# Two token tiles share more of the channel mixer's first pass, with fp32 weight pieces staged in the token mixer's buffers and another tile's rotary projections moved forward

**Profile.** The page is one execution under the profiler, slowest core; times in us unless marked ns, Lnnn a source line. Parts: engine busy times, 40 slices in busy tenths (PEclk is TensorE's granted clock), DMA queues, the critical chain, the costliest instruction groups (busy, mean ns, idle before and its releaser), DMA issues.

```text
span 3153.1 us, 45342 instructions; the slowest of 8 cores (3140.9 to 3153.1 us)
## 1 busy us (share of the span) xinstructions
PE 3030.4 (96%) x14816; PEld 1398.3 (44%) x14816; DVE 1369.4 (43%) x2957; ACT 1153.3 (37%) x1878; POOL 1114.0 (35%) x1103
## 2 busy tenths in 40 slices
PE   4999989899999999999999999999999999999998
PEld 1444434444444444444444444444444444444443
DVE  4736214615536163451625536164451625527133
ACT  3573645223333333343333333333333333332241
POOL 2444214514425153341514425153341524425140
PEclk8999989999999999999999999999999999999999
DMA  9897799677767777677686767777667676776565
GB/s 246 242 255 212 247 283 258 203 219 204 210 194 207 218 217 203 190 210 204 213 228 196 205 201 215 216 224 204 184 211 210 211 225 194 207 198 201 180 188 157
DMA packets 489654, 669.19 MB, mean 212 GB/s; under 512 B 336720, under 2 KB 361424, under 8 KB 469968
## 3 DMA queue, kind: packets, MB, share of 16 engines
q1 hardware_dynamic: 480976, 662.10, 72.1%
q0 software_dynamic: 8448, 4.20, 1.1%
HBM read 529.88 MB, written 60.82 MB: 187 GB/s over the span
## 4 chain that ended last, share of the span: by engine, by line
PE 86%; DVE 5%; issue 3%; DMA 2%; ACT 1%; SPq 1%; POOL 1%; DVEq 0%; POOLq 0%; ACTq 0%
PE psF L545 54%; PE psM L545 32%; DVE rsc L525 3%; SPq L513 1%; DMA ringM<-mw 1%; ACT xsb L519 1%; DMA ringF<-fw 1%; DMA xb<-x 0%; POOL st L525 0%; DVE st L789 0%; POOL xb L525 0%; DVE xb L536 0%; ACT ug L519 0%; ACT ringF L637 0%; DVE PT L525 0%
## 5 line engine op out<-in xcount | busy, mean ns | idle before, releaser
L545 PE MATMUL psF<-A,ringF 128*128 128x512 bf16 x4160 | 933.4, 381 | 31.7 <-DMA ringF<-fw 18.6
L545 PE MATMUL psM<-ringM,A 128*128 128x512 bf16 x3904 | 892.8, 380 | 7.3 <-DMA A<-yb 2.4
L545 PE MATMUL psF<-ringF,hT 128*128 128x512 bf16 x4096 | 892.1, 380 | 4.3 <-DMA ringF<-fw 4.1
L525 POOL TENSOR_TENSOR st<-st,mhalf 128x1 f32<-128x1 f32 (+1 forms) x384 | 251.0, 654 | 1150.1 <-DVE st L532 1120.6
L545 PEld LDWEIGHTS psF<-A,ringF 128*128 128x128 bf16 x4160 | 406.5, 98 | 517.4 <-issue 45.6
L545 PEld LDWEIGHTS psF<-ringF,hT 128*128 128x128 bf16 x4096 | 400.8, 98 | 487.8 <-issue 9.0
L545 PEld LDWEIGHTS psM<-ringM,A 128*128 128x128 bf16 x3904 | 378.3, 98 | 456.6 <-issue 19.0
L519 ACT ACTIVATE fsc<-psF 128x512 f32<-128x512 f32 x516 | 301.7, 591 | 415.5 <-PE psF L545 404.2
L525 POOL TENSOR_TENSOR hT<-fsc 128x512 bf16<-128x512 f32 x256 | 272.3, 1064 | 388.4 <-ACT fsc L519 375.6
L519 ACT ACTIVATE xsb<-xb 128x1024 bf16<-128x1024 f32 x200 | 210.0, 1050 | 479.6 <-DVE xb L525 438.3
L525 DVE TENSOR_TENSOR hT<-fsc 128x512 bf16<-128x512 f32 x256 | 218.2, 853 | 356.6 <-ACT fsc L519 356.0
(11 more groups left out here) (99 smaller groups left out, 1844.3 us busy)
## 6 DMA issues: line engine op xcount, KB each, us to landing
ringF<-fw SPq DMA_DIRECT2D x466, 512.0 KB, 4.5
ringM<-mw SPq DMA_DIRECT2D x142, 1024.0 KB, 6.7
xb<-x SPq DMA_DIRECT2D x64, 512.0 KB, 7.3
out<-xb SPq DMA_DIRECT2D x64, 512.0 KB, 5.6
xst<-x SPq DMA_DIRECT2D x56, 512.0 KB, 5.5
fw<-ringF SPq DMA_DIRECT2D x32, 512.0 KB, 6.7
pp<-w_ff SPq DMA_DIRECT2D x18, 512.0 KB, 7.5
wple<-w_ff SPq DMA_DIRECT2D x17, 512.0 KB, 8.2
```

The costliest lines, as they stand in the source:

```text
L525: self.S.add(eng, lambda e: e.tensor_tensor(out=_ap(out), in0=_ap(in0), in1=_ap(in1), op=op), reads=reads, writes=writes, dur=dur, after=a ...
L545: last = e.matmul(o, l, r, start=s0, stop=s1)
```

**Timings so far.**

| what | before |
|---|---|
| time, median of 3 runs | 3160.37 us (lowest 3158.46) |
| profiled execution | 3154.83 us, span 3153.1 us on the slowest core |
| spans of the 8 cores | 3140.9 to 3153.1 us, granted clock 0.989 to 0.992 |
| busy share of TensorE, VectorE, ScalarE, GpSimd | 96%, 43%, 37%, 35% |
| chain that ended last | TensorE 86%, VectorE 5%, issue 3%, DMA 2% |
| matmuls | 14816, 3030.4 us busy |
| DMA | 669.19 MB, mean 212 GB/s |
| matmuls, channel mixer, w_ff1 and w_ff2 | 933.4 us and 892.1 us busy |

**Computes.**

```python
h = rmsnorm(x, g_mix)
q, k, v, g, u, sv = split(h @ w_in)              # 1024 -> 6 x 512
r = chunk_retention(rotary(q), rotary(k) * 128 ** -0.5, v)
y_ret = silu(g) * (layernorm(r) * ret_norm_g)
y_sg = spatial_gating(gelu(u), gelu(sv), w_s, b_s, sg_norm_g)
x = x + concat(y_ret, y_sg) @ w_out              # 1024 -> 1024
x = x + square(relu(rmsnorm(x, g_ffn) @ w_ff1)) @ w_ff2   # 1024 -> 4096 -> 1024
x = x + sigmoid(rmsnorm(x, g_ple) @ w_ple_gate) * (p @ w_ple)
return rmsnorm(x, g_final)
```

**Change tried.** Tiles 0 and 1 share all 16 units of w_ff1. Of the second half of the w_ff2 units, those of the first output half are used by tile 0 and read again from the scratch for tile 1; those of the second output half are used by both. These pieces, and those of the gate, are staged in a new pool of five buffers that lies in the token mixer's memory (`qk`, `v`, `svn`, `ktok`), as soon as the operations of tile 2 that read it are done. Tile 3's first norm and its q and k projections with the rotary step (`ropes`) are recorded ahead of tile 2's output projection; its v projection (`values`) comes behind. Tile 2's input loads count as bulk transfers.

```diff
-PAIR = 14
+        self.stg["stgC"] = [flat(self.qk[:, 0:4, :]), flat(self.qk[:, 4:8, :]), flat(self.v[:, :, :]),
+                            flat(self.svn[:, :, :]),
+                            self.ktok[:, :, :, :].rearrange("p h b d -> p (h b d)").bitcast(F32)]
+        S.pool("stgC", 5, True)
...
     def unit(...)
-                     bulk=True)
+                     bulk=True, after=self.ctx_ops if name == "stgC" else ())
...
     def mixer1(self, tiles, P, stages=None, pre=None):
+        self.ropes(tiles, P, stages, pre)
+        self.values(tiles, P, stages)
...
     def mixer2(...)
-                    self.load_x(t, b)
+                    self.load_x(t, b, t == 2)
...
     def ffn_pair(self, A, P):
+        C = ("stgC",)
...
-    def ffn_rest(self, t, A, n0, P, stages=None):
-        sl = list(range(16 * t, 16 * t + 16))
-        for n in range(n0, 16):
-            s, keys = self.unit("F", n, stages)
-            for f2 in range(2):
-                self.ff1(2 * n + f2, s, keys, f2, A, sl[2 * (n - 8) + f2], P)
+        for n in range(8, 16):
+            self.ff1_pair(n, A, P)
+        keys = self.ctx.qkk + self.ctx.ktk + self.ctx.vk + self.ctx.svk
+        self.ctx_ops = sum((self.S.readers[k] for k in keys), [])
         for dh in range(2):
-            self.ff2_stream(t, dh, 4, 8, sl, P, stages)
+            units = [self.unit("F", 20 + dh * 8 + g, C) for g in range(4)]
+            self.ff2(0, units, dh, sl[0], P)
+            if dh:
+                self.ff2(1, units, dh, sl[1], (1, 1))
+        gates = [self.unit("M", 8, C, late=150), self.unit("M", 9, C, late=150)]
+        self.late_weights()
+        A3 = self.norm1(3, False)
+        self.load_rot(3, self.ctx)
+        self.stage_over("stgC", keys)
+        self.ff2_stream(1, 0, 4, 8, sl[1], (1, 1))
+        return gates, A3
...
     def record(self):
-        self.ffn_pair([A0, A1], (0, 1))
-        for n in range(8, PAIR):
-            self.ff1_pair(n, [A0, A1], (0, 1))
-        self.ffn_rest(0, A0, PAIR, (0, 1), STAGES)
-        early = None
-        for t in range(1, NT):
+        gates, A3 = self.ffn_pair([A0, A1], (0, 1))
+        Ag = self.gate_norm(0)
+        self.gate(0, Ag, (1, 0), gates)
+        self.ropes([(3, self.ctx, A3)], (1, 0))
+        A1 = self.mixer2([(2, An)], (1, 0))[0]
+        for t in range(2, NT):
...
-            Ag = early or self.gate_norm(t - 1)
-            early = None
-            self.gate(t - 1, Ag, (t, 0), STAGES if t == 1 else None)
-            if t > 1 and not last:
+            Ag = self.gate_norm(t - 1)
+            if t == 2:
+                An = A3
+                self.values([(3, self.ctx, A3)], (t, 0))
+            self.gate(t - 1, Ag, (t, 0))
+            if t > 2 and not last:
                 self.mixer1([(t + 1, self.ctx, An)], (t, 0))
+            if not last:
                 self.mixer1b([(t + 1, self.ctx, An)], (t, 0))
-            if t == 1:
-                self.ffn_rest(1, A1, PAIR, (1, 1))
-                early = self.gate_norm(1)
-            else:
-                self.ffn(t, A1, (t, 1))
+            self.ffn(t, A1, (t, 1))
```

More of the change, by code:

```diff
@@ L493, in declare @@
                     "stgH": [flat(hT[:, 4 * i:4 * i + 4, :]) for i in range(1, 3)]}
-        self.stg_casts = {"stg": [], "stgH": [], "xst": []}
+        self.stg["stgC"] = [flat(self.qk[:, 0:4, :]), flat(self.qk[:, 4:8, :]), flat(self.v[:, :, :]),
+                            flat(self.svn[:, :, :]),
+                            self.ktok[:, :, :, :].rearrange("p h b d -> p (h b d)").bitcast(F32)]
+        self.stg_casts = {"stg": [], "stgH": [], "stgC": [], "xst": []}
+        self.ctx_ops = []
         S.pool("stg", 3, True)
         S.pool("stgH", 2, True)
+        S.pool("stgC", 5, True)
         S.pool("ringX", 2, True)
@@ L507, in declare, with dma @@
                         ("psF", self.psF), ("fsc", self.fsc))
-    def dma(self, eng, out, in_, reads, writes, key, nbytes, transpose=False, bulk=False, late=0):
+    def dma(self, eng, out, in_, reads, writes, key, nbytes, transpose=False, bulk=False, late=0, after=()):
         def fn(e):
@@ L515, in dma @@
         return self.S.add(eng, fn, reads=reads, writes=writes, dma=key, dur=nbytes / 285e3,
-                          lat=1.3 if transpose else 0.5, bulk=bulk, late=late)
+                          lat=1.3 if transpose else 0.5, bulk=bulk, late=late, after=after)
     def act(self, out, in_, func, reads, writes, n=512, reserve=(), after=(), **kw):
@@ L599, in weight_src, with unit @@
                 for q in range(2)]
-    def unit(self, ring, n, stages=None, pool=None, after=()):
+    def unit(self, ring, n, stages=None, pool=None, after=(), late=150):
         parts = 4 if ring == "M" else 2
@@ L626, in unit @@
         self.dma("sp", dr, dst, keys, [("scr", ring, n)], ("ws", s.pool, s), nb, bulk=True,
-                 late=150 if ring == "M" else LATE_F)
+                 late=late if ring == "M" else LATE_F)
         return s, keys
@@ L718, in mixer1, with ropes @@
     def mixer1(self, tiles, P, stages=None, pre=None):
-        S, psM = self.S, self.psM
+        self.ropes(tiles, P, stages, pre)
+        self.values(tiles, P, stages)
+    def ropes(self, tiles, P, stages=None, pre=None):
         for u in range(2):
@@ L727, in mixer1, with values @@
                     self.ktokens(c)
+    def values(self, tiles, P, stages=None):
         s, keys = self.unit("M", 2, stages)
@@ L980, in gate_norm, with gate @@
         return A
-    def gate(self, t, A, P, stages=None, units=None):
+    def gate(self, t, A, P, units=None):
         S, psM = self.S, self.psM
[L984 to L987, removed]
         self.load_p(t)
@@ L1008, in gate @@
                     self.final(t, b)
-        return units
     def final(self, t, b):
```

**Effect.** The kernel now needs 0.68% less time.

| | before | after |
|---|---|---|
| time, median | 3162.93 us | 3145.01 us |
| ratio, 95% interval | 1 | 0.9932, 0.992 to 0.9945 (21.5 us less) |
| median of the cores' spans, two dies | 3146.8 and 3152.4 us | 3125.1 and 3128.5 us |
| DMA, matmuls | 669.19 MB, 14816 | 666.04 MB, 14816 |
| TensorE idle from 400 to 640 us, mean of the 8 cores | 31.1 us | 12.6 us |

In some executions of either kernel one die runs at a lower clock; ratios leave these out, medians do not. The idle is 240 us less the mean busy time of TensorE over the cores. From 240 to 400 us it is the same in both (busy 159.4 and 159.1 us).

What follows compares the result with a forecast made beforehand. TensorE was taken to bound the kernel, with about 37 us of idle and clock loss from 400 to 600 us. With 10 to 17 us staying, 20 to 27 us are saved, likeliest 22: 3138 us, range 3122 to 3160.

Steps and rivals of the forecast that it cites:

- TensorE bounds the kernel: Over the last 2353 us TensorE idles only 32 us, and the change leaves the number of matmuls alone.
- only the stretch around 400 to 600 us can give: Only where the last fp32 weight pieces are loaded, cast and written back, from 400 to 600 us, can time be saved.
- 37 us of idle and clock loss: Five disturbed 20 us windows from 400 to 600 us: 28.7 us TensorE idle plus 8.8 us lost to lower clock.
- 10 to 17 would stay: Of the 37 us, 10 to 17 us remain through gate units, tile 3's input and the tile 0 to 2 handover.
- forecast saving of 22 us: Likeliest saving within an expected 20 to 27 us, all from the stretch from 400 to 600 us.
- units that no longer serve one tile: Freshly staged weight units serving tile 0 alone fall from ten (34 us work, 50 us transfers) to four; twelve serve both.
- 10 us of re-reads: Six re-reads of weight units, 3 MB, go away and free 10 us of transfers.
- the chain of store, load and projection: Store of tile 0, load of tile 2, mixer's output projection: an order crowded into the same stretch, counted among what is left.
- 300 GB/s: Rough transfer rate near full DMA share, giving about 5 us for a fresh unit's 1.5 MB.
- five more staging buffers let loads run ahead: Between 400 and 600 us, five added staging buffers allow earlier weight loads; no separate size given.
- tile 3's projections would be filler: Tile 3's rotary projections, 64 matmuls or 14 us, fill TensorE's waits in the stretch from 400 to 600 us.
- The way to the other side: Gate units, tile 3's earlier input and re-reads queue on one DMA issuer; ring waits return, some 10 us more: 3170 us.

**Why the prediction was right in its time and only in part in its cause.**

**The main cause.** The change saves 21.5 us of 3163 us (ratio 0.9932). Most of it is idle of TensorE from 400 to 640 us, 31.1 us down to 12.6 us (mean of the 8 cores); in the same stretch the granted clock rises from 0.94 to 0.98. Two things are needed together for some 14 us of it: two tiles sharing more weight units, and fp32 pieces staged outside the memory of `wple`, `gfin` and `pp`, the tensors that the gate of a tile (and the final norm) needs. Sharing alone left the time where it was (3162 to 3166 us beside 3164 to 3172 us), staging alone cost 0.28%, the two together gave 0.9954. With four new buffers instead of five the ratio was 0.9955. What matters is that the three tensors come free early: with five new buffers and these three held back the ratio was 0.9995; which of them counts most was not tried. With the two parts together the gate of tile 0 starts at 443 us on the mean of the cores, where it starts at 464 us with the sharing alone. So 59 matmuls of tile 1's w_ff2 stay behind the gate and fill the time in which tile 0 is stored and tile 2 loaded. With the sharing alone none stays and TensorE waits 18.0 us for tile 2's input, with the three tensors held back 8 stay and it waits 17.7 us, and with the two parts together it waits 5.3 us. The rest, 5 to 7 us by ratios whose intervals overlap, goes with tile 3's early projections.

**That TensorE bounds the kernel, and that only the stretch around 400 to 600 us can give: right.** The matmuls are the same 14816, and the last 2300 us idle 30 us as before (32 us).

**That 37 us of idle and clock loss stood there, of which 10 to 17 would stay: right to about a microsecond.** On the profiled core 12.9 us of idle stayed. By the undisturbed 94 matmuls in 20 us, the two windows at a clock of 0.83 lost 2.9 + 2.2 = 5.0 us more, together 17.9 us, just above the range. The forecast saving of 22 us met 21.5 us, in part by luck: the 10 to 17 us were not summed from the parts of the change, and one of the parts works otherwise than it was told.

**That the saving comes from units that no longer serve one tile (10 us of re-reads, fewer transfers per matmul): needed, but this step failed as the cause.** The sum compared bytes with matmuls over the whole stretch. With sharing alone the bytes did go (669.19 to 666.04 MB), and the wait for the weight ring fell from 22.7 to 13.2 us, but the wait for tile 2's input rose from 0.6 to 18.0 us. The 72 matmuls of tile 1 that had filled the way from tile 0's gate to tile 2's output projection were now shared or done ahead of the gate, and the gate itself came right behind the cast into `wple`, a buffer still busy with staging. So the idle only moved. The prediction named the chain of store, load and projection, but as something that would merely stay. Its 300 GB/s was also high: from 400 to 520 us the cores moved 274 GB/s before and 277 GB/s after.

**That five more staging buffers let loads run ahead: right in effect, wrong in mechanism.** The fp32 pieces did not run ahead: with sharing and the new buffers the gate's pieces are asked for from 422 to 436 us, with sharing alone from 414 to 435 us. The end of an overlay of memory gave the time. The Trainium skill, "DMA: Bandwidth & Descriptors", section "Rules for kernel authors", says to issue a DMA early, compute, and wait for it late. The runs agree for the held tensors: with the second w_ple piece asked for at 386 us the ratio is 0.9954, at 451 us with the same buffers 0.9995. They do so only together with the sharing: with staging alone that piece was asked for at 380 us and the kernel was slower.

**That tile 3's projections would be filler: right, and smaller than their 14 us.** Without them one wait of 12.5 us stands ahead of tile 2's output projection and the idle is 21.0 instead of 12.6 us. In time that is about 5 us (0.9948 and 0.9932, intervals overlapping), so the exact share stays open.

**The way to the other side,** ring waits that return behind the gate's units (3170 us), did not come in the change, but it is what the change does without the sharing: a ring wait of 17.8 us, a ratio of 1.0027, and 3173 to 3176 us.

**What to carry to other kernels.**

When a buffer lends its memory to staging, its own load cannot start before the last piece is cast; look in the trace for the consumer that begins right behind that load, before counting buffers or bytes. Work that fills a wait is a resource: moving it forward removes one wait and can open the next, so follow the serial chain (here gate, store, load, projection) and count the work that is left to fill it (here 72, 0, 59 and 8 matmuls with waits of 0.6, 18.0, 5.3 and 17.7 us). Where a change has several parts, run each one alone and in pairs; here two parts worth nothing or less gave 14 us together.

**What was not expected of the hardware.**

More staging buffers did not bring more bytes: from 400 to 520 us the cores moved 274 GB/s on average before, at a DMA share of 0.98, and 277 GB/s after, at 1.00. The gate's fp32 pieces of 512 KB took a median of 8.8 to 11.3 us from issue to landing with five buffers, where they took 8.2 to 10.1 us before.

Waits of TensorE cost more than their length: in the run after the change 64 matmuls took 16.2 us behind a wait of 5.9 us and 14.0 us behind one of 2.0 us. The granted clock behind the first is 0.50, the lower of TensorE's two levels (1.2 of 2.4 GHz), from 491 to 495 us and 1.00 again from 497 us; behind the second it stays at 1.00. On the slowest core of every profiled execution, from 400 to 640 us, eleven such groups of 64 stand behind waits of 3.9 to 18.0 us; they took 15.4 to 16.6 us, no more behind the longest than behind the shortest.
